# A router between two layers' stages: residual scaled channel by channel, and one expert task unrolled

### What does this kernel compute?

```python
xp = xp + g1 * merge_branches(...)
h2 = rmsnorm(xp, norm2_g[l]) * (1.0 + sc2) + sh2
logits = (h2 @ w_router).astype(F32)
top_v, top_i = lax.top_k(logits, 2)
y = sum over e of gates[..., e] * swiglu(h2, w_ex_gate[e], w_ex_up[e], w_ex_down[e])
xp = xp + g2 * y
```

### What was edited?

- **Scaling.** DVE scales each residual channel group by the second norm's scale as soon as it is done, into a new tile `xscaled` (two `tensor_scalar` each, behind a wait for its own last write). PE multiplies the plain router weights by `xscaled`, and turns `xscaled` to rows; `h2_scale` then multiplies by the root and adds the shift row in one instruction. The tile `wscaled`, POOL's two additions and DVE's addition for block 2 go. Because `xtok2` needs the unscaled residual, PE turns `xT` as well, three blocks more.
- **Rows.** Four columns are turned instead of six, ahead of the second half of the first two out-projection slots; POOL loads two rows instead of four.
- **Ranks.** One subtraction and one comparison with a small margin take the place of two comparisons, a product and a sum.
- **Order on VectorE.** Block 0 is scaled, then the ranks, then block 1, then the 0/1 columns, then block 2, and only then the maximum for the softmax. `first_low(0)` and `first_low(1)` move ahead of the end of the task list and of the token positions, and these (`first_choice`) move into task 0, behind low part 3.
- **Task 0** is unrolled on DVE, and on SP, whose loads for slots 6 to 17 no longer need the number of tasks. `side_slots` moves from behind slot 0 to behind slot 3, `side_tokens` to DVE's step 4, behind low part 6. `slots_of` gets a wait for `idx_ready`.
- `keep_warm` is left with four matmuls ahead of the positions, and none behind.

The diff, cut to its core:

```diff
+        xscaled = at("xscaled", KD * T, oraw_at + 2048, shape=[KD, T])
...
+            for s in range(MRAW, E_UNIT):
+                sp.wait_ge(lo_done, split_count(n0 + s - MRAW + 1))
+                expert_slot(expert(0), s)
             sp.wait_ge(pos_ready, 1)
...
-            for b in range(2):
-                pool.wait_ge(h2_scaled, b + 1)
-                pool.tensor_tensor(h2tok[:, b, :], h2tok[:, b, :], mrows[:, 3 if b == 0 else 2, :], ALU.add).then_inc(h2_shifted, 1)
...
+                    if l == 1 and half == 1:
+                        modulation_rows()
+                        router_shift()
...
             def router():
-                pe.wait_ge(res_done, 14)
-                router_shift()
+                square_sums(3, slice(0, 1))
                 router_part(range(4))
-                square_sums(3)
-                pe.wait_ge(res_done, 16)
-                residual_turned(0)
-                router_part(range(4, 8)).then_inc(rt_rows, 1)
+                pe.wait_ge(res_done, 15)
+                tokens_turned(xscaled, 0, range(4))
+                square_sums(3, slice(1, 2))
+                pe.wait_ge(x_scaled, KD)
+                tokens_turned(xscaled, 0, range(4, KD))
+                router_part(range(4, KD)).then_inc(rt_rows, 1)
                 pe.wait_ge(rstd_ready, 4)
-                residual_turned(1)
+                tokens_turned(xscaled, 1)
...
                 mm.then_inc(rt_done, 1)
-                residual_turned(2)
-                keep_warm(6, 12)
+                tokens_turned(xscaled, 2)
+                pe.wait_ge(h2_scaled, 1)
+                tokens_turned(xT, 0)
+                keep_warm(6, 4)
                 pe.wait_ge(sel_ready, 1)
...
                 mm.then_inc(pos_mm, 1)
-                keep_warm(7, 8)
+                for b in range(1, BLK):
+                    pe.wait_ge(h2_scaled, b + 1)
+                    tokens_turned(xT, b)
...
             def slots_of(n):
 
                 pe.wait_ge(gat_ready, n + 3)
+                pe.wait_ge(idx_ready, n - 1)
...
-                    if s == 0 and isinstance(q, int) and q == 0:
+                    if s == 3 and isinstance(q, int) and q == 0:
                         side_slots()
...
+                act.wait_ge(h2_scaled, BLK)
+                act.dma_start(h2d.rearrange("(b p) d -> p b d", p=P), h2tok[:, :, :]).then_inc(h2_out, 16)
+                residual_turned(2)
                 act.wait_ge(rt_sub, 1)
...
+                    if l == 1:
+                        dve.wait_ge(res_done, 8 * l + m + 1)
+                        for v, t in ((0, slice(P, T)), (1, slice(0, P))):
+                            x = dve.tensor_scalar(xscaled[:, m, t], xT[:, m, t], amul[:, 1, 1, m, v:v + 1], None, ALU.mult)
+                        x.then_inc(x_scaled, 1)
...
-                for b in range(2):
-                    h2_scale(b)
+                h2_scale(0)
                 dve.wait_ge(rt_done, 1)
...
-                dve.tensor_tensor(gt, other, mine, ALU.is_gt)
-                link(dve.tensor_tensor(eq, other, mine, ALU.is_equal))
-                link(dve.tensor_tensor(eq, eq, first_wins, ALU.mult))
-                link(dve.tensor_tensor(gt, gt, eq, ALU.add))
-                link(dve.tensor_reduce(sel, gt, X, ALU.add))
+                link(dve.tensor_tensor(ahead, other, mine, ALU.subtract))
+                link(dve.tensor_tensor(ahead, ahead, first_wins, ALU.is_gt))
+                link(dve.tensor_reduce(sel, ahead, X, ALU.add))
                 dve.tensor_scalar(sel, sel, 1.5, None, ALU.is_lt).then_inc(sel_ready, 1)
...
+                h2_scale(1)
+                dve.wait_ge(x2_tr, BLK)
                 dve.wait_ge(pos_mm, 1)
...
+                h2_scale(2)
+                link(dve.tensor_reduce(mx, lg, X, ALU.max))
...
-                    if more or s + 2 < E_UNIT:
+                    if (more or s + 2 < E_UNIT) and not (s == 0 and isinstance(q, int)):
                         expert_lo(s + 2, q)
+                    if s == 1 and isinstance(q, int):
+                        first_choice()
...
+                    if s == 4 and isinstance(q, int):
+                        side_tokens()
...
             def experts():
+                expert_task(0, True)
                 dve.wait_ge(pos_ready, 1)
...
-                side_tokens()
-                with dve.Fori(0, last) as q:
+                with dve.Fori(1, last) as q:
```

More of the change, by code:

```diff
@@ L646, in _ @@
                 expert_slot(expert(0), s)
+            for s in range(MRAW, E_UNIT):
+                sp.wait_ge(lo_done, split_count(n0 + s - MRAW + 1))
+                expert_slot(expert(0), s)
             sp.wait_ge(pos_ready, 1)
             last = sp.value_load(tasks[0:1, NQ:NQ + 1], min_val=N_EXP - 1, max_val=MAX_TASKS - 1)
-            with sp.Fori(0, last) as q:
+            w = expert(sp.value_load(tasks[0:1, 1:2], min_val=0, max_val=N_EXP - 1))
+            for s in range(E_UNIT, E_UNIT + MRAW):
+                sp.wait_ge(lo_done, split_count(n0 + s - MRAW + 1))
+                expert_slot(w, s % E_UNIT)
+            with sp.Fori(1, last) as q:
                 w, after = [expert(sp.value_load(tasks[0:1, bass.ds(i, 1)], min_val=0, max_val=N_EXP - 1))
@@ L819, in square_sums @@
                     parts[1:1] = [ssum[:, 1, :]] + [macc[:, m, :] for m in (4, 5, 6)]
-                for n, part in enumerate(parts):
+                for n, part in list(enumerate(parts))[some or slice(None)]:
                     left = len(parts) - n
@@ L1170, in out_projection @@
                     n = out_slot(l, j)
[L1171 to L1177, removed]
                     pe.wait_ge(lo_done, split_count(n + 1))
@@ L1180, in out_projection, with modulation_rows @@
                     wide(l, n, slot(n, KD), (hhi, hlo))
-            def router_part(ks):
[L1184 to L1188, removed]
+            def modulation_rows():
+                for i, c in enumerate((SH2, G2)):
+                    for v in range(2):
+                        mm = pe.transpose(ps[0:KD, 7, (2 * i + v) * P:(2 * i + v + 1) * P], mods[:, 1, c:c + KD, v], ident)
+                mm.then_inc(g2_tr, 1)
+            def router_part(ks):
+                pe.wait_ge(x_scaled, ks[-1] + 1)
+                for k in ks:
+                    g = 32 * (k % 4)
+                    mm = pe.matmul(ps[g:g + 32, 7, 0:T], wrout[:, k, :], xscaled[:, k, :], start=(k < 4), stop=(k >= 4),
+                                   tile_position=(0, g))
                 return mm
             def router_shift():
+                pe.wait_ge(wrout_in, 16)
                 for k in range(KD):
                     g = 32 * (k % 4)
-                    mm = pe.matmul(ps[g:g + 32, 0, 0:2], wrout[:, k, :], mods[:, 1, SH2 + k, :], start=(k < 4), stop=(k >= 4),
+                    mm = pe.matmul(ps[g:g + 32, 5, 0:2], wrout[:, k, :], mods[:, 1, SH2 + k, :], start=(k < 4), stop=(k >= 4),
                                    tile_position=(0, g))
@@ L2004, in _ @@
                         hi(out_slot(l, j + 2))
+                    if l == 1 and j == 0:
+                        act.wait_ge(g2_tr, 1)
+                        act.activation(modrow[0:KD, :], ps[0:KD, 7, :], copy).then_inc(g2_ready, 1)
+                        act.wait_ge(rt_rows, 1)
+                        act.activation(lrow[:, T:T + 2], ps[:, 5, 0:2], copy).then_inc(lrow_ready, 1)
                     if j:
@@ L2124, in modulations @@
                 if l == 1 and 1 in norms:
-                    dve.wait_ge(wrout_in, 16)
-                    for v in range(2):
-                        x = dve.tensor_tensor(wscaled[v][:, :, :], wrout[:, :, :],
-                                              amul[:, 1, 1, :, v:v + 1].to_broadcast([P, KD, 32]), ALU.mult)
-                    x.then_inc(mods_ready, 1)
+                    dve.tensor_scalar(margin[:, :], tri, -2.0 ** -125, None, ALU.mult)
                 if 0 in norms:
@@ L2406, in router, with first_choice @@
                 dve.memset(fin[:, 0, 2:3], 0.0).then_inc(yv_ev, 1)
-                first_low(0)
+                first_low(1)
+                expert_lo(2, 0)
+            def first_choice():
+                base, row, begins = tk[:, 4, :], rowx[:, 0], tk[:, 6, 0:8]
+                sel = selz[:, 24:48].rearrange("p (b e) -> p b e", b=BLK)
                 dve.tensor_scalar(base, slotc[:, P:P + NQ], float(P), 1.0, ALU.mult, ALU.add)
@@ L2424, in router @@
                                        ALU.subtract))
-                first_low(1)
             def shares():
```

76 lines of the change are left out of this document (30 added, 46 removed).

### What does the profiler show before the change?

The page is one execution under the profiler, slowest core; times in us unless marked ns, Lnnn a source line. Parts: engine busy times, 40 slices in busy tenths (PEclk is TensorE's granted clock), DMA queues, the critical chain, the costliest instruction groups (busy, mean ns, idle before and its releaser), DMA issues.

```text
span 1477.2 us, 22384 instructions
## 1 busy us (share of the span) xinstructions
PE 1447.2 (98%) x8951; PEld 1278.3 (87%) x8951; DVE 907.3 (61%) x1078; ACT 729.4 (49%) x867; POOL 59.7 (4%) x59
## 2 busy tenths in 40 slices
PE   7999999999999999999999999999999999999997
PEld 5788969789999999998889879699888888888884
DVE  4543265555644345427532373737899999989887
ACT  4433354453432243225434272733478787787754
POOL 0100000000000000001000000001200000000030
PEclk9999999999999999999999999999999999999999
DMA  9854365468763355264532371645599999999991
GB/s 327 287 175 150 114 212 183 131 203 274 236 198 105 116 141 142 100 229 128 170 125 87 106 235 59 215 157 195 172 390 395 391 391 394 390 387 385 349 336 60
DMA packets 228714, 326.48 MB, mean 221 GB/s; under 512 B 8437, under 2 KB 154774, under 8 KB 228366
## 3 DMA queue, kind: packets, MB, share of 16 engines
q1 hardware_dynamic: 219728, 296.02, 58.6%
q0 software_dynamic: 6832, 25.88, 5.0%
q10 hardware_dynamic: 2062, 3.24, 0.6%
HBM read 310.14 MB, written 14.97 MB: 220 GB/s over the span
## 4 chain that ended last, share of the span: by engine, by line
PE 91%; DVE 4%; DMA 3%; ACT 1%; issue 1%; SPq 0%; POOL 0%; DVEq 0%; ACTq 0%; POOLq 0%
PE ps L763 26%; PE ps L765 25%; PE ps L764 25%; PE ps L780 2%; PE ps L1001 2%; PE ps L1035 1%; PE ps L1019 1%; DMA mrows<-g2d 1%; DMA raw<-in_w_ex_down_dram 1%; DMA early<-in_w_ada_dram 1%; PE ps L856 1%; PE ps L1323 1%; DMA raw<-in_w_ada_dram 1%; PE ps L1283 0%; PE ps L980 0%
## 5 line engine op out<-in xcount | busy, mean ns | idle before, releaser
L763 PE MATMUL ps<-hhi,whi 128*128 128x384 f32 x824 | 277.1, 336 | 0.3 <-DVE hidlo L2654 0.3
L765 PE MATMUL ps<-hhi,wlo 128*128 128x384 f32 x824 | 275.8, 335 | 0.0
L764 PE MATMUL ps<-hlo,whi 128*128 128x384 f32 x824 | 275.8, 335 | 0.0
L2044 DVE TENSOR_TENSOR wlo<-raw,whi 128x2048 fp32r<-128x2048 f32 x65 | 148.7, 2289 | 174.4 <-ACT whi L1546 162.5
L763 PEld LDWEIGHTS ps<-hhi,whi 128*128 128x128 f32 x824 | 154.8, 188 | 2.6 <-issue 2.0
L764 PEld LDWEIGHTS ps<-hlo,whi 128*128 128x128 f32 x824 | 154.9, 188 | 0.3
L765 PEld LDWEIGHTS ps<-hhi,wlo 128*128 128x128 f32 x824 | 154.8, 188 | 0.0
L2535 DVE TENSOR_TENSOR wlo<-mraw,whi 128x2048 fp32r<-128x2048 f32 (+2 forms) x72 | 143.5, 1992 | 14.5 <-ACT whi L1815 14.2
L2535 DVE TENSOR_TENSOR wlo<-raw,whi 128x2048 fp32r<-128x2048 f32 (+2 forms) x72 | 144.3, 2019 | 11.5 <-ACT whi L1815 11.2
L1546 ACT ACTIVATE whi<-raw 128x2048 fp32r<-128x2048 f32 x60 | 114.6, 1912 | 72.1 <-PE ps L765 58.9
L1815 ACT ACTIVATE whi<-mraw 128x2048 fp32r<-128x2048 f32 (+2 forms) x72 | 120.9, 1679 | 56.2 <-PE ps L765 55.5
(11 more groups left out here) (422 smaller groups left out, 2505.0 us busy)
## 6 DMA issues: line engine op xcount, KB each, us to landing
raw<-in_w_ada_dram SPq DMA_DIRECT2D x62, 512.0 KB, 5.6
raw<-in_w_gate_dram SPq DMA_DIRECT2D x48, 512.0 KB, 4.6
raw<-in_w_ex_up_dram SPq DMA_DIRECT2D x24, 1024.0 KB, 9.3
raw<-in_w_ex_down_dram SPq DMA_DIRECT2D x24, 1024.0 KB, 8.2
raw<-in_w_in_dram SPq DMA_DIRECT2D x43, 512.0 KB, 5.9
raw<-in_w_ex_gate_dram SPq DMA_DIRECT2D x16, 1024.0 KB, 8.0
mraw<-in_w_ex_gate_dram SPq DMA_DIRECT2D x16, 1024.0 KB, 9.3
mraw<-in_w_ex_down_dram SPq DMA_DIRECT2D x16, 1024.0 KB, 9.1
```

Of the source, the lines that this page charges most:

```text
L763: pe.matmul(out, s[0], m[0], start=first, stop=False, **kw)
L764: pe.matmul(out, s[0], m[1], start=False, stop=False, **kw)
L765: return pe.matmul(out, s[1], m[0], start=False, stop=last, **kw)
L2044: dve.tensor_tensor(wlo[:, n % RING, :], raw[:, n % RING, :], whi[:, n % RING, :].bitcast(F32), ALU.subtract).then_inc(lo_done, 1)
```

### How long did it take before?

| | |
|---|---|
| median of 3 runs | 1479.89 us (1479.78 to 1481.34) |
| the profiled execution's own time | 1478.86 us |
| its span, first to last instruction | 1477.2 us |
| PE busy | 1447.2 us, 98% of the span |
| VectorE busy | 907.3 us, 61% |
| ScalarE busy | 729.4 us, 49% |
| GpSimd busy | 59.7 us, 4% |
| 16 DMA engines, mean | 221 GB/s |

### Did it help?

Change in run time: +0.19%.

The changed kernel takes **1483.18 us**, median of 19 runs (1481.44 to 1485.21); the kernel before took 1480.77 beside it on the same chip (19 runs, 1479.35 to 1482.30). The ratio is 1.0019, 95% interval 1.0013 to 1.0025: **slower by 1.9 to 3.7 us**. The interval straddles the bound of 0.2% at which the forecast called a change slower; that it is a loss at all is clear.

What follows compares the result with a forecast made beforehand. PE, busy all the time in a 47 us expert task, was taken as the bound. Terms -2.9 + 4.8 + 1.5 = +3.4 us took the profiled 1478.86 to 1482.3, the median to 1483.3, range 1479.6 to 1486.0.

Steps and rivals of the forecast that it cites:

- Out projection: zero: Out projection: the new scaling on VectorE, at most 0.8 us per channel group, costs the kernel zero, at worst 0.5 us.
- Router, PE and VectorE: marks at 1044.1: Router: with the subtraction at 0.36 us, VectorE has the marks at 1044.1 instead of 1048.3.
- First rows at 1049.1: After the router, PE starts the first rows at 1049.1, where they started at 1052.76.
- Start of task 0: 2.9 sooner: First expert task: starts at about 1055.1, 2.9 us sooner, once VectorE's task list and memsets are done.
- a start of task 0 after 1056.5: Sign of error: if the first expert task starts after 1056.5, the forecast's router part is wrong.
- Inside task 0: 4.8: First expert task: PE stops some 0.85 us for low part 4 and 3.85 us at slots_of, together 4.8.
- The clock: 1.5: Behind the stop at slots_of: PE at half clock loses 1.5 us, bounds 0 and twice 1.6.
- The upper bound named for the first rows: First rows: 1.25 us idle ahead of the third transposes may bring half clock; taken as 0, upper bound 1 us.
- The clock stayed up: Rival: same stop, but half clock falls into the idle time or doesn't come; 1481.8 us, chance 0.15.
- VectorE was late: The rival's other side: VectorE is not late for slots_of(2) in task 0, saving 4.8 + 1.5; 1477.0 us, chance 0.12.
- The start did gain less: Rival: the router's subtraction takes 2.50 us and task 0 starts only 1.5 us sooner; 1484.7 us, chance 0.13.

Runs made afterwards that it cites:

- e5: Kernel before without POOL's two additions, leaving out the shift row for token blocks 0 and 1; 1476.79 us, kernel before beside it 1480.29.
- e6: Kernel before with the new subtraction and margin comparison for the ranks, POOL's additions kept; 1479.73 us, kernel before beside it 1480.29.
- e4: Changed kernel with the order of task 0 taken back, so the router part alone; 1476.32 us, kernel before beside it 1480.47.
- e7: Changed kernel with the three memsets that free task 0 moved ahead of first_low(0); 1482.29 us, kernel before beside it 1480.29.
- e1: Changed kernel with slots_of(2) moved from behind slot 4 to behind slot 6 in task 0; 1478.78 us, kernel before beside it 1480.47.
- e11: Changed kernel with side_tokens one step later, behind low part 7 instead of 6; 1485.35 us, kernel before beside it 1479.95.
- e2: Changed kernel with 14 matmuls without a use ahead of slots_of(2) in task 0; 1482.24 us, kernel before beside it 1480.47.
- e8: Changed kernel with slots_of(2) behind slot 6, first_choice in VectorE's step 0, memsets ahead of first_low(0); 1476.38 us, kernel before beside it 1480.29.
- e3: Changed kernel with first_choice in VectorE's step 0 instead of step 1; 1480.26 us, kernel before beside it 1480.47.
- e9: Router part alone (e4) plus five matmuls without a use ahead of the wait for scaled block 2; 1476.19 us, kernel before beside it 1479.95.
- e10: The three moves together (e8) plus five matmuls without a use ahead of the wait for scaled block 2; 1475.84 us, kernel before beside it 1479.95.

### Why was the prediction right, and where its sizes were off?

The forecast was 1483.3 us, slower; measured were 1483.18. The mechanism held, but the nearly exact number is luck. The forecast started from 1479.89, the median of three runs, and the kernel before took 1480.77 over 19; the difference was forecast at +3.4 us and measured at +2.4 (1.9 to 3.7 by the ratio). A start 0.9 too low and a difference 1.0 too high cancel. Some terms of the sum were off in opposite directions as well.

**Out projection: zero.** The `tensor_scalar` pairs take 0.55 us (16 in eight rows like `xscaled` at 1021.29), less than the 0.8 allowed, and PE shows no wait of its own there. Right.

**Router, PE and VectorE: marks at 1044.1.** They were done at 1045.08, or 1044.2 when the 0.9 us that this execution was late beforehand is taken off. The subtraction at 0.36 was right, and the reason given for it, POOL, is shown by e5 and e6. The page SBUF — State Buffer of the Trainium skill (section "Who interferes with whom") has VectorE instructions with two inputs in SBUF and a GpSimd one that reads SBUF exclude each other; e5 and e6 agree with it, by 0.36 against 1.22 to 2.50 us.

**First rows at 1049.1.** 1049.95, or 1049.1. PE is the late engine at the positions, as said. It then waits 1.35 us for block 2, near the 1.25 named.

**Start of task 0: 2.9 sooner.** With the 0.9 taken off, 2.4 in this trace, and 2.4 in e4's as well (1055.48, less the 0.2 that this execution was early beforehand). The part that was mis-sized is the end of the task list. Its first instructions were on time (1054.14), but two casts, priced within an undisturbed 1.83 (0.17 and 0.15 of it in the kernel before), took 0.55 and 0.47, ending when POOL had issued the loads of `rows`, and the memsets came behind them. PE was held 1.03 us by the memsets, where the forecast had 0.7 (1054.4 to 1055.1). e7 shows that this was the wait: with the memsets ahead, it is gone. The forecast had named a start of task 0 after 1056.5 as a sign that the router's part is wrong, and it started at 1056.51; with the 0.9 taken off, 1055.65, it stays clear of that. In the medians the whole router part is worth 4.2 us, with 2.9 inside its interval of 1.9 to 5.0, so this term was more likely too small than too large there. The profiled execution of e4 took 3.3 us less than that of the kernel before, 2.6 up to the start of task 0 and 0.7 behind slot 5. The rest up to 4.2 has no row: the profiled execution of the kernel before was itself a fast one.

**Inside task 0: 4.8.** The copy was put at 19.25 after the start and slot 5 at 19.4; they came at 19.05 (1075.56 - 1056.51) and 19.41. The wait for low part 4 was 0.89 (0.85 said), the one at `slots_of` 3.53 (3.85 said). The other 0.4 lies at the edges of the two stops: a matmul there runs to its end (0.39 us) where otherwise the next starts 0.23 us behind its start, and the first rows behind a stop take a little longer. e1 (4.1 us back) and e11 (3.0 more) show it to be the cause.

**The clock: 1.5.** The profile has about 1.6; e2 gives 0.6 to 0.9 back in the medians and 1.6 by the ratios, with a half clock elsewhere in its one profiled execution. That the half clock comes is shown; its price in the time stays open within the bounds of 0 and 3.2. The upper bound named for the first rows, 1 us at half clock, was right as to place and too small: 1.7 in e2 and e8.

**The rivals.** The clock stayed up in none of the profiled executions with a stop of over 2 us. VectorE was late by the whole of what was said. The start did gain less, by the casts and not by the subtraction.

**The sum.** Router part and loss were to be -2.9 and +6.3. The medians say -4.2 and +6.5. The forecast of the difference was 1.0 too high, and the two terms each within 1.3.

### What carries over to other kernels?

A wait put into PE's queue costs what stands ahead of its producer in the other engine's queue, not what the producer takes: here a copy of 0.15 us stopped PE for 3.5, because a low part, a product and another low part had to be done first. Before such a wait goes in, count both queues from a common start; moving the consumer two slots later gave back 4.1 us. A change that bundles a gain and a loss should be timed in parts: here the median showed +2.4 where -4.2 was to be had. And where VectorE works beside POOL, price an instruction by a row that ran alone and by a row that ran beside the other: here 0.36 us and 1.22 to 2.50. Last, line two profiles up on an instruction ahead of the change before positions are compared; here 0.9 us of what looked like a late start of task 0 came from ahead of the change.

### What did the runs show that I had not expected?

**The same idle time did not always bring half clock.** PE's idle time of 1.35 us ahead of the turning of block 2 was in the profiled executions of the change, e1, e2, e3, e4, e7, e8 and e11. Behind it the transposes took 1.09 or 1.10 us in six of them, and 1.72 and 1.69 us at half clock in e2 and e8. Each of the idle times of 2.2 us and more (before, the change, e3, e7, e11) was followed by it; the one of 1.6 us in e6 was not. In e11, behind 5.75 us, all three stretches from 1076 to 1082 stand at 0.50, where the change had 3.4 us of it. So one profiled execution doesn't tell whether a short stop costs half clock.

**A cast was stretched beside POOL's issue of transfers.** The cast of 128x15 took 0.55 us and that of 128x1 0.47, in the change and in e4; both lie over POOL's row of the loads (kernel after):

```profile
1054.57 1.75 POOL L718 DMA_DIRECT2D rows<-g2d  x2 [34.68 <-DMA h2d<-h2tok]
```

In the kernel before, the same two casts took 0.17 and 0.15 (at 1056.35 and 1056.43), and POOL's loads came behind them, at 1058.14. The change brought `h2` out earlier, and so the loads over the casts. The other profiles bear this out. In the eight in which the casts lie over these loads (the change, e1, e3, e4, e7, e9, e10, e11) the first takes 0.55 to 0.62 us, and both end within 0.03 us of the end of POOL's row. In the five in which they don't, it takes 0.17. Two of the five, e2 and e8, have the loads where the change has them; there the half clock under the first rows had put the casts behind the loads (kernel e2):

```profile
1056.99 0.17 DVE L2412 CAST tasks<-tk 128x15 int32<-128x15 f32 x1
```

No experiment moved the loads on purpose, but with thirteen profiles on one side or the other this is more than a coincidence of two rows. It cost no more than the 0.4 us by which the memsets came later.
